# A hybrid encoder layer on one core: two barriers without GpSimd's drain, grouped roots and waits, other places for five loads, four warming products

## Chip, core and metric

One core of a Trainium2 chip runs the whole kernel. The metric is the device time of one execution in microseconds (us), the median of the runs.

## What is computed

The reference is one inference step of a single layer for two request groups that share the weights: 1024 prompt rows with 16 meta rows ahead of them, and 64 sample rows with a cache, 1104 rows of 1024 floats in all. Cut to what matters:

```python
hn = _rmsnorm(h, attn_norm)
z = hn @ w_in                                   # one projection for both head groups
q = einsum('bsc,chd->bshd', _rmsnorm(cq, q_norm), w_uq)
q_lat = einsum('bshn,chn->bshc', q[..., :64], w_uk)
o_mla = einsum('bshc,chv->bshv', attend(q_lat, q_rope, ckv, krope), w_uv)
o_hg, s_new = _hgrn2(hq, hf, hi, hg, lb, hg_gnorm, s0)   # gated recurrence, 4 heads
h = h + concat([o_mla, o_hg]) @ w_o
t = _rmsnorm(h, ffn_norm)
# top-1 of 4 groups, top-2 of its 4 experts; gates from two softmaxes
for e in range(16):
    y = y + gates[:, e] * ((silu(t @ w1[e]) * (t @ w3[e])) @ w2[e])
h = h + y
out = _rmsnorm(h, final_norm)                   # meta rows dropped
```

## The kernel before

All engines run one hand-written program each, tied by semaphores; no scheduler moves anything. Rows lie in nine tiles, eight of 128 and a last one with the 64 sample and 16 meta rows. Large products are made from float32 operands split into a high and a low part (`high`, `low`), three products for one.

The program has three phases. At the end of each, `end_phase` (line 327) lets TensorE (PE), VectorE (DVE), ScalarE (ACT) and GpSimd (POOL) drain, raise `phase_end` by one each, and wait for all four; SyncE (SP) waits for `phase_end` only at the head of attention and before it loads the final weights. At the end of the third phase DVE raises the semaphore itself (line 1821) and goes on with its first adds before it waits.

**Phase 0** is the input projection. SP stores its results by way of `stage` to DRAM; the twelve f stores (line 1945) are the last.

**Phase 1** is attention together with the recurrence, a list `STEPS` that every engine walks in the same order. `attention_loads` (line 668) is SP's part. It begins with the cache, `wuk`, `wuv` and `wuq`, waits for the stores of phase 0, and then loads f and q (`load_fq`, lines 674 and 675) and v and g (`load_vg`) of the first tile. The steps begin with the cached key tiles (`kb`), then `hs`, in which DVE makes the first k and q of the recurrence from f and q (lines 1114 and 1115), and then for each head a key product (`kn`, needs `wuk`), a key tile and a level of the recurrence (`h`, line 960 for the first two levels). `wuq` is wanted at the first `q` step, behind the seventh head. The phase ends with tile 7's norm: POOL makes the root (`rsqrt_mean`, lines 1956 and 1959: a multiply-add and a power, with a wait between them), DVE scales the row and makes the logits (line 1227).

**Phase 2** is the experts. DVE alone makes the routing tables (`moe_dve`, from line 1633 on) and at its end the token list (line 1735); PE helps with two products per step (lines 1542 to 1550). POOL then gathers the rows of a slot (line 1392), PE transposes them (line 1568), and 32 slots of 128 rows follow, each with a high and a low part of its expert's weights. A slot's result goes from `y_row` to `y_dram` by SP (lines 1349 and 1368).

**The end.** Every row has two results in `y_dram`. POOL fetches the first of each tile to `ya` in the last slots (`fetch_first`), waits for `phase_end` and the last y stores, and fetches the second to `yb` (line 1406). DVE adds the first results (line 1786) and then the second (line 1839); ACT squares and sums each row (line 1520); POOL makes one root for each tile; DVE multiplies by root and final weights into `y_out` (`finish`, line 1832, six buffers `FB`), running `LAG` = 5 tiles behind its second adds; SP stores (lines 1377 and 1379).

## Time and profile before

| | us |
|---|---|
| median of 3 runs | 1286.23 |
| lowest and highest of them | 1285.06, 1296.19 |
| profiled execution, its own time | 1288.34 |
| profiled execution, its span | 1286.4 |
| PE busy | 1104.2 (86%) |
| DVE busy | 734.0 (57%) |
| ACT busy | 519.3 (40%) |
| POOL busy | 376.3 (29%) |
| mean granted clock of PE, of full speed | 0.937 |
| DMA | 242.84 MB, mean 189 GB/s |

Attention begins at about 264 us, the router at 856, the first slot's products at 886, and the last slot's end at 1240. Times in the views are microseconds from the span's start. Lines are those of the kernel before. In a row of a stretch the busy time (and count) of PE, its weight loads, DVE, ACT and POOL stand behind the stretch's length. A bracket at a timeline row's end is the idle time of the engine before it and what released it; "issue" in the chain is time that the profile gives to no instruction; an engine's name with a q is its sequencer, DMA issues and drains among others. PE's float32 products show as two instructions each.

### The profile page before, as it was taken

What the parts mean: (1) busy time and instruction counts of PE and PEld (TensorE: products, weight loads), DVE (VectorE), ACT (ScalarE), POOL (GpSimd) and SP (SyncE); (2) the same over time, 40 slices, a digit from 0 to 9 for tenths busy, and PEclk for the clock granted to TensorE, in tenths of its full rate; (3) what the DMA queues carried; (4) which work ended last, traced back from release to release, by engine and by line L of the source; (5) the groups of instructions that cost most, each with busy time, mean ns of one, the idle gap of its engine ahead of it and who ended that gap; (6) DMA issues with size and microseconds to landing.
All of it is one profiled execution on the core that took longest, in us unless ns stands there. A gap on an engine that the chain in (4) does not pass through costs nothing.

```text
span 1286.4 us, 18334 instructions
## 1 busy us (share of the span) xinstructions
PE 1104.2 (86%) x5855; PEld 888.5 (69%) x5855; DVE 734.0 (57%) x1348; ACT 519.3 (40%) x935; POOL 376.3 (29%) x378
## 2 busy tenths in 40 slices
PE   5999999969878989899899999945889899898940
PEld 4898899945466777777777786734667777677730
DVE  4320510146656656656465654447776778777866
ACT  4434122123422222322323222305777778777713
POOL 2100400001621111101010101103565666666657
PEclk9999999978989899999999998976999999999985
DMA  7340141141787666574545453805987676776567
GB/s 268 95 152 1 58 136 48 48 105 43 261 268 279 220 214 216 209 247 162 197 148 197 148 181 139 294 33 196 328 284 258 225 260 229 252 237 213 221 220 262
DMA packets 105765, 242.84 MB, mean 189 GB/s; under 512 B 15248, under 2 KB 63840, under 8 KB 95456
## 3 DMA queue, kind: packets, MB, share of 16 engines
q0 software_dynamic: 23328, 122.17, 27.1%
q1 hardware_dynamic: 81600, 117.94, 27.0%
q10 hardware_dynamic: 768, 1.84, 0.4%
q8 instruction: 40, 0.66, 0.2%
q14 instruction: 29, 0.24, 0.1%
HBM read 243.31 MB, written 48.94 MB: 227 GB/s over the span
## 4 chain that ended last, share of the span: by engine, by line
PE 56%; DMA 11%; DVE 10%; issue 9%; ACT 6%; POOL 4%; SPq 2%; POOLq 1%; ACTq 0%; DVEq 0%
DMA below<-in_w 8%; PE ps L1007 6%; PE ps L879 4%; PE ps L897 4%; PE ps L2103 4%; PE ps L2105 4%; PE ps L2104 4%; PE ps L966 3%; DVE low L1761 3%; PE ps L1045 3%; PE ps L1046 3%; PE ps L1049 3%; PE ps L2098 3%; PE ps L2097 3%; PE ps L2099 2%
## 5 line engine op out<-in xcount | busy, mean ns | idle before, releaser
L1761 DVE TENSOR_TENSOR low<-below,high 128x1024 fp32r<-128x1024 f32 x128 | 192.1, 1547 | 72.9 <-ACT high L1459 59.7
L1429 POOL TENSOR_TENSOR low<-below,high 128x1024 fp32r<-128x1024 f32 x64 | 146.5, 2307 | 105.9 <-ACT high L1480 105.9
L1557 PE MATMUL ps<-high 128*128 128x512 f32 x384 | 157.8, 411 | 15.3 <-DVE low L1771 10.6
L1559 PE MATMUL ps<-high,low 128*128 128x512 f32 x384 | 152.5, 397 | 0.0
L1558 PE MATMUL ps<-low,high 128*128 128x512 f32 x384 | 152.1, 396 | 0.0
L1459 ACT ACTIVATE high<-below 128x1024 fp32r<-128x1024 f32 x128 | 129.4, 1052 | 44.0 <-DMA below<-in_w 43.9
L616 ACT ACTIVATE arena<-ps 128x512 f32<-128x512 f32 (+8 forms) x100 | 51.7, 527 | 190.7 <-PE ps L879 190.2
L879 PE MATMUL ps<-arena 128*128 128x128 f32 (+4 forms) x613 | 96.7, 282 | 12.1 <-ACT arena L859 3.4
L762 POOL DMA_DIRECT2D high<-wo_dram x34 | 18.8, 552 | 295.9 <-PE ps L1049 285.1
L1956 POOL TENSOR_SCALAR arena<-arena 128x1 f32<-128x1 f32 (+5 forms) x38 | 19.1, 502 | 275.5 <-ACT arena L837 118.8
L1557 PEld LDWEIGHTS ps<-high 128*128 128x128 f32 x384 | 73.7, 192 | 35.5 <-issue 18.5
L879 PEld LDWEIGHTS ps<-arena 128*128 128x128 f32 (+4 forms) x613 | 74.5, 153 | 26.7 <-issue 14.8
L897 PE MATMUL ps<-arena 128*128 128x64 f32 (+2 forms) x624 | 83.7, 269 | 10.8 <-ACT arena L616 4.5
L1007 PE MATMUL ps<-arena 96*128 96x512 f32 (+3 forms) x192 | 84.2, 552 | 6.3 <-ACT arena L853 6.3
L897 PEld LDWEIGHTS ps<-arena 128*128 128x128 f32 (+2 forms) x624 | 77.2, 190 | 16.6 <-ACT arena L616 8.9
L2103 PE MATMUL ps<-high 128*128 128x512 f32 (+3 forms) x216 | 84.1, 389 | 3.3 <-DVE low L2145 3.3
L853 ACT ACTIVATE arena<-ps,arena 80x320 f32<-80x320 f32 (+8 forms) x72 | 51.3, 713 | 87.6 <-DVE arena L1214 86.3
L1559 PEld LDWEIGHTS ps<-high,low 128*128 128x128 f32 x384 | 73.4, 191 | 16.3
L1558 PEld LDWEIGHTS ps<-low,high 128*128 128x128 f32 x384 | 73.9, 192 | 13.9
L2105 PE MATMUL ps<-high,low 128*128 128x512 f32 (+3 forms) x216 | 82.8, 384 | 0.0
L2104 PE MATMUL ps<-low,high 128*128 128x512 f32 (+3 forms) x216 | 82.8, 383 | 0.0
L1480 ACT ACTIVATE high<-below 128x1024 fp32r<-128x1024 f32 x64 | 65.1, 1054 | 5.5 <-DMA below<-in_w 5.4
(240 smaller groups left out, 2251.0 us busy)
## 6 DMA issues: line engine op xcount, KB each, us to landing
below<-in_w SPq DMA_DIRECT2D x256, 256.0 KB
high<-wo_dram POOLq DMA_DIRECT2D x36, 1024.0 KB, 5.3
low<-wo_dram POOLq DMA_DIRECT2D x36, 1024.0 KB, 7.7
below<-in_w POOLq DMA_DIRECT2D x64, 512.0 KB
y_dram<-arena SPq DMA_DIRECT2D x32, 512.0 KB, 6.4
arena<-in_x_prompt SPq DMA_DIRECT2D x15, 512.0 KB
below<-in_w_in SPq DMA_DIRECT2D x14, 512.0 KB, 7.8
out<-arena SPq DMA_DIRECT2D x9, 512.0 KB, 2.6
```

The source lines that it names most:

```text
L879: ins = pe.transpose(ps[0:width, 4 + g % 2, n * P:n * P + rows], src, ident[0:rows, 0:rows])
L897: ins = pe.matmul(ps[0:R, 6, hd * VD:(hd + 1) * VD], p_t[0:w, ip % 2, n, 0:R], v_rows[0:w, kb, hd * VD:(hd + 1) * VD], start=hd == 0 and g ...
L1007: ins = pe.matmul(ps[0:R, bank + n // 512, 0:m], q_t[0:QD, hd, 0:R], k_t[0:QD, hd, n:n + m], start=True, stop=True)
L1429: pool.tensor_tensor(w2_lo[s % UN][:, c], w2_in[:, c], w2_hi[s % UN][:, c].bitcast(F32), ALU.subtract).then_inc(s_w2lo, 1)
L1459: act.activation(chunk(w13_hi[j], c), chunk(w13_in, c), ACT.Copy).then_inc(s_w13hi, 1)
L1557: pe.matmul(out, x_hi, w_hi, start=start, stop=False)
L1558: pe.matmul(out, x_hi, w_lo, start=False, stop=False)
L1559: return pe.matmul(out, x_lo, w_hi, start=False, stop=stop)
L1761: dve.tensor_tensor(chunk(w13_lo[j], c), chunk(w13_in, c), chunk(w13_hi[j], c).bitcast(F32), ALU.subtract).then_inc(s_w13lo, 1)
L2103: pe.matmul(out, x_hi[:, kc, toks], wh[:, kc, 0:nn], start=kc == 0, stop=False)
L2104: pe.matmul(out, x_hi[:, kc, toks], wl[:, kc, 0:nn], start=False, stop=False)
L2105: ins = pe.matmul(out, x_lo[:, kc, toks], wh[:, kc, 0:nn], start=False, stop=kc == KC - 1)
```

## The change

It touches eight places.

1. Head of attention: `wuk` and `wuv` are loaded from ACT's queue, as ACT's first work in the phase; `wuq` goes behind v and g on SP's.
2. Second barrier: POOL raises `phase_end` by a memset of one float (`spare`) instead of a drain; DVE drains and raises it without waiting, and waits for all four only before it sets `seg`.
3. PE makes four products of the identity with 512 columns of the table behind the token-list products, into a PSUM bank that nothing reads.
4. Last barrier: POOL's drain becomes the same memset.
5. The final weights are loaded by SP when the last slot's first product is done, between the last two y stores, to an address that the last slot's weights leave free.
6. The fetches signal in groups: the first results in three (`FIRST`), the second in seven (`SECOND`, tiles 5 and 6 together and 7 and 8 together); DVE waits for a group.
7. The roots are made in four groups (`ROOTS`): tiles 0 to 3, 4 to 6, 7, 8.
8. Five output buffers instead of six; `finish` runs six tiles behind instead of five.

```diff
+WARM = 4
-    FB = 6
-    LAG = 5
+    FB = 5
+    LAG = 6
+    SECOND = [range(t, t + 1) for t in range(5)] + [range(5, 7), range(7, NT)]
+    FIRST = [range(0, 2), range(2, 5), range(5, NT)]
+    ROOTS = [range(0, 4), range(4, 7), range(7, 8), range(8, NT)]
@@ attention_loads (SP)
-        sp.dma_start(wuk, w_uk[0].rearrange("c h n -> c (h n)")).then_inc(s_wkv, 16)
-        sp.dma_start(wuv, w_uv[0].rearrange("c h n -> c (h n)")).then_inc(s_wkv, 16)
-        sp.dma_start(wuq, w_uq[0].rearrange("(c p) h n -> p c (h n)", p=P)).then_inc(s_wuq, 16)
         for slot in range(Z_STAGE):
             sp.wait_ge(s_stage[slot], 16 * len(range(slot, len(Z_SLOT), Z_STAGE)))
         load_fq(0)
         load_vg(0)
+        sp.dma_start(wuq, w_uq[0].rearrange("(c p) h n -> p c (h n)", p=P)).then_inc(s_wuq, 16)
@@ attention_act
+        act.dma_start(wuk, w_uk[0].rearrange("c h n -> c (h n)")).then_inc(s_wkv, 16)
+        act.dma_start(wuv, w_uv[0].rearrange("c h n -> c (h n)")).then_inc(s_wkv, 16)
@@ moe_loads (SP)
         for s in range(SLOT_TILES - 3, SLOT_TILES):
+            if s == SLOT_TILES - 1:
+                sp.wait_ge(s_mh, SLOT_TILES)
+                sp.dma_start(fin_b, final_norm.rearrange("(a n) -> a n", a=1).to_broadcast([P, D])).then_inc(s_fin_w, 16)
             store_y(s)
             sp.dma_start(y_dram[s * P:(s + 1) * P, :], y_row[:, s % UN, :]).then_inc(s_yst[s % UN], 16)
-        sp.wait_ge(phase_end, 12)
-        sp.dma_start(fin_b, final_norm.rearrange("(a n) -> a n", a=1).to_broadcast([P, D])).then_inc(s_fin_w, 16)
@@ moe_pool
-                ).then_inc(s_yab[t], 16)
+                ).then_inc(s_yb[of(SECOND, t)] if k else s_ya[of(FIRST, t)], 16)
-        end_phase(pool, 2)
+        pool.memset(spare, 0.0).then_inc(phase_end, 1)
+        pool.wait_ge(phase_end, 12)
-        for t in range(NT):
-            R = MOE_ROWS[t]
-            rsqrt_mean(y_stat[0:R, 1, t:t + 1], y_stat[0:R, 0, t:t + 1], D, s_ysq, s_yrs, t + 1)
+        for ts in ROOTS:
+            R = MOE_ROWS[ts[0]]
+            cols = slice(ts[0], ts[-1] + 1)
+            rsqrt_mean(y_stat[0:R, 1, cols], y_stat[0:R, 0, cols], D, s_ysq, s_yrs, ts[-1] + 1)
@@ moe_pe
         ins.then_inc(s_tokt, 1)
+        for n in range(WARM):
+            pe.matmul(ps[:, 5, :], tab[:, C_ID:C_ID + P], tab[:, C_ID:C_ID + 512], start=True, stop=True)
@@ moe_dve
+        dve.wait_ge(phase_end, 8)
         dve.memset(seg.rearrange("p (e t) -> p e t", e=NE)[:, :, 1:], 1.0)
-                dve.wait_ge(s_yab[t], 16)
+                dve.wait_ge(s_ya[of(FIRST, t)], 16 * len(FIRST[of(FIRST, t)]))
-            dve.wait_ge(s_yrs, t + 1)
+            dve.wait_ge(s_yrs, of(ROOTS, t) + 1)
-            dve.wait_ge(s_yab[t], 32)
+            dve.wait_ge(s_yb[of(SECOND, t)], 16 * len(SECOND[of(SECOND, t)]))
@@ program of POOL
         attention_pool(pool, rsqrt_mean)
-        end_phase(pool, 1)
+        pool.memset(spare, 0.0).then_inc(phase_end, 1)
+        pool.wait_ge(phase_end, 8)
@@ program of DVE
         attention_dve(dve, link)
-        end_phase(dve, 1)
+        dve.drain().then_inc(phase_end, 1)
```

How it moves instructions is shown at three places, in rows of each engine's program (line, operation, output and input, and the semaphores it waits for). First SP at the head of attention, before:

```order
L686 DMA arena<-in_cache_ckv 128x2x128 [waits phase_end]
L687 DMA arena<-in_cache_krope 128x2x32
L688 DMA arena<-in_w_uk 128x512
L689 DMA arena<-in_w_uv 128x512
L690 DMA arena<-in_w_uq 128x2x768
L674 DMA arena<-f_dram 128x4x80 [waits s_stage3,s_stage4,s_stage2,s_stage5,s_stage1,s_stage0]
L675 DMA arena<-q_dram 128x4x80
```

SP at the same place, of the changed kernel:

```order
L691 DMA arena<-in_cache_ckv 128x2x128 [waits phase_end]
L692 DMA arena<-in_cache_krope 128x2x32
L679 DMA arena<-f_dram 128x4x80 [waits s_stage3,s_stage4,s_stage2,s_stage5,s_stage1,s_stage0]
L680 DMA arena<-q_dram 128x4x80
L688 DMA arena<-v_dram 80x512
L689 DMA arena<-g_dram 80x512
L697 DMA arena<-in_w_uq 128x2x768
```

The three weight loads left the place in front of f and q; one of them stands behind g.

Second, POOL from its last first-result fetches to the roots, before (`arena<-y_dram` is a fetch, the rows behind them are the roots; the drain has no row, its place is in front of the wait for `phase_end`):

```order
L1406 DMA arena<-y_dram,arena 64x1024
L1406 DMA arena<-y_dram,arena 128x1024 [waits s_yst1,s_yst0,phase_end]
L1406 DMA arena<-y_dram,arena 128x1024 x7
L1406 DMA arena<-y_dram,arena 64x1024
L1956 TENSOR_SCALAR arena<-arena 128x1 [waits s_ysq]
L1959 TENSOR_TENSOR arena<-arena 128x1 [waits s_pool]
```

POOL at the same place, of the changed kernel:

```order
L1417 DMA arena<-y_dram,arena 64x1024
L1449 MEMSET arena 128x1
L1417 DMA arena<-y_dram,arena 128x1024 [waits s_yst1,s_yst0,phase_end]
L1417 DMA arena<-y_dram,arena 128x1024 x7
L1417 DMA arena<-y_dram,arena 64x1024
L1972 TENSOR_SCALAR arena<-arena 128x4 [waits s_ysq]
L1975 TENSOR_TENSOR arena<-arena 128x4 [waits s_pool]
L1972 TENSOR_SCALAR arena<-arena 128x3 [waits s_ysq]
L1975 TENSOR_TENSOR arena<-arena 128x3 [waits s_pool]
```

The memset is new, and a pair of root operations now covers four or three tiles; before, nine pairs of one tile each followed.

Third, DVE's last adds and finishes, before (line 1839 is a second add, line 1832 a finish):

```order
L1839 SCALAR_TENSOR_TENSOR arena<-arena 128x1024 [waits s_yab4,s_comb]
L1839 SCALAR_TENSOR_TENSOR arena<-arena 128x1024 [waits s_yab5,s_comb]
L1832 SCALAR_TENSOR_TENSOR arena<-arena 128x1024 [waits s_yrs,s_fin_w]
L1839 SCALAR_TENSOR_TENSOR arena<-arena 128x1024 [waits s_yab6,s_comb]
L1832 SCALAR_TENSOR_TENSOR arena<-arena 128x1024 [waits s_yrs]
L1839 SCALAR_TENSOR_TENSOR arena<-arena 128x1024 [waits s_yab7,s_comb]
```

DVE at the same place, of the changed kernel (line 1855 is a second add, line 1848 a finish):

```order
L1855 SCALAR_TENSOR_TENSOR arena<-arena 128x1024 [waits s_yb4,s_comb]
L1855 SCALAR_TENSOR_TENSOR arena<-arena 128x1024 [waits s_yb5,s_comb] x2
L1848 SCALAR_TENSOR_TENSOR arena<-arena 128x1024 [waits s_yrs,s_fin_w]
L1855 SCALAR_TENSOR_TENSOR arena<-arena 128x1024 [waits s_yb6,s_comb]
L1848 SCALAR_TENSOR_TENSOR arena<-arena 128x1024 [waits s_yrs]
L1855 SCALAR_TENSOR_TENSOR arena<-arena 64x1024 [waits s_yb6,s_comb]
```

The first finish moved behind the add of tile 6, and the adds of tiles 5 and 6 wait for one semaphore.

## Rows read from the trace of the kernel before

**Rows 1.** Chain of waits, 225 to 312 us (start, length, what).
```profile
263.45 0.32 SPq L1945
...
266.49 0.60 SPq L674
267.15 7.25 DMA arena<-q_dram
```

**Rows 2.** Timeline of PE, 262 to 300 us (start, length, work, [idle before]).
```profile
275.51 2.07 PE L960 MATMUL ps<-arena 128*128 128x256 f32 x4 [3.60 <-DVE arena L1115]
...
281.12 1.03 PE L960 MATMUL ps<-arena 128*128 128x256 f32 x4
```

**Rows 3.** DMA issues, 248 to 275 us (count, KB each, us to landing).
```profile
arena<-in_w_uq SPq DMA_DIRECT2D x1, 768.0 KB, 6.9
f_dram<-arena SPq DMA_DIRECT2D x4, 184.0 KB, 1.9
```

**Rows 4.** Issues of line 675, the q loads of attention.
```profile
DMA to landing us min/median/max: 3.5/5.5/7.3
```

**Rows 5.** Stretches, head of attention (last three: PEclk, DMA share, GB/s).
```profile
277.00:279.00 2.00, 2.00 (x5) 0.47 (x4) 1.41 (x4) 0.00 (x0) 0.00 (x0) 0.50 0.34 7
```

**Rows 6.** Chain of waits, 828 to 900 us.
```profile
848.02 7.89 POOLq L329
...
877.31 4.95 DMA arena<-hn_dram,arena
```

**Rows 7.** Timeline of all engines, 846 to 893 us.
```profile
850.49 0.24 DVE L1227 SCALAR_TENSOR_TENSOR arena<-ps,arena 128x20 f32<-128x20 f32 x1 [0.47 <-PE ps L1062]
855.94 0.19 DVE L1633 TENSOR_REDUCE arena<-arena 128x9 f32<-128x36 f32 x1 [5.21 <-POOLq L329]
...
863.46 0.17 DVE L1677 MEMSET arena<- 128x128 f32 x1
...
882.39 1.94 PE L1568 MATMUL ps<-arena 128*128 128x128 f32 x8 [6.41 <-DMA arena<-hn_dram,arena]
```

**Rows 8.** Chain of waits, 1215 to 1290 us.
```profile
1240.22 9.11 issue
...
1250.10 0.94 POOL arena L1406
```

**Rows 9.** Issues of line 1368, the last three y stores.
```profile
L1368 SPq DMA_DIRECT2D y_dram<-arena x3: 332/333/354, 1228.2 to 1241.0; - x3
...
DMA to landing us min/median/max: 5.6/6.0/6.8
```

**Rows 10.** Stretches, behind the last slot.
```profile
1242.00:1244.00 2.00, 0.00 (x0) 0.00 (x0) 2.00 (x3) 0.00 (x0) 0.00 (x0) 0.84 1.01 350
```

**Rows 11.** DMA issues, 1240 to 1250 us.
```profile
arena<-in_final_norm SPq DMA_DIRECT2D x1, 512.0 KB, 4.8
```

**Rows 12.** Timeline of POOL, 1240 to 1285 us.
```profile
1256.32 1.64 POOL L1406 DMA_INDIRECT arena<-y_dram,arena  x1 [0.31 <-issue]
1258.26 1.35 POOL L1406 DMA_INDIRECT arena<-y_dram,arena  x1 [0.30 <-issue]
...
1269.41 1.47 POOL L1959 TENSOR_TENSOR arena<-arena 128x1 f32<-128x1 f32 x1
...
1274.99 0.55 POOL L1959 TENSOR_TENSOR arena<-arena 128x1 f32<-128x1 f32 x1
```

**Rows 13.** Timeline of DVE, 1217 to 1290 us.
```profile
1241.02 8.45 DVE L1786 SCALAR_TENSOR_TENSOR arena<-arena 128x1024 f32<-128x1024 f32 x7
...
1279.57 1.28 DVE L1832 SCALAR_TENSOR_TENSOR arena<-arena 128x1024 f32<-128x1024 f32 x1 [0.72 <-POOL arena L1959]
1281.57 1.28 DVE L1832 SCALAR_TENSOR_TENSOR arena<-arena 64x1024 f32<-64x1024 f32 x1 [0.71 <-POOL arena L1959]
```

**Rows 14.** DMA issues, 1258.25 to 1258.45 us: the fetch of tile 6.
```profile
arena<-y_dram,arena POOLq DMA_INDIRECT x1, 6.2
```

**Rows 15.** Issues of line 1377, the output stores.
```profile
DMA to landing us min/median/max: 2.6/2.6/3.1
```

More of the change, by code:

```diff
@@ L308, in hybrid_layer @@
     r = Region(moe_free[1][1] + KC * 2 * FF)
+    fin_b = r.take(D)
     y_out = r.take(FB, D)
-    fin_b = r.take(D)
     y_sq = r.take(D)
@@ L313, in hybrid_layer @@
     assert r.at <= moe_free[2][0]
+    spare = Region(arena_floats - 4).take(1)
     h1_dram = nc.dram_tensor("h1_dram", [T, D], F32).ap()
@@ L1285, in hybrid_layer @@
     s_res = sem("s_res")
-    s_yab = [sem(f"s_yab{i}") for i in range(NT)]
+    s_yb = [sem(f"s_yb{i}") for i in range(len(SECOND))]
+    s_ya = [sem(f"s_ya{i}") for i in range(len(FIRST))]
     s_comb = sem("s_comb")
@@ L1295, in hybrid_layer, with of @@
     assert EARLY == SLOT_TILES - 4 and EARLY % UN == 0
+    def of(groups, t):
+        return next(n for n, ts in enumerate(groups) if t in ts)
     def uses(j):
```

## The prediction

> **What bounds the kernel now.** I read the chain of waits first, over the whole span and then in three stretches around the edited places, and asked at each place which wait ends last. After that the timelines of single engines gave the duration of every instruction named, and the issue views gave the time from a DMA's issue to its landing. The kernel has no single bound: the chain passes from TensorE to a weight load, to VectorE, and at both barriers to GpSimd. So the edits must be priced place by place, and what one place gives is kept only because all later work starts on events and not at fixed times.
>
> At the head of attention the reader is to see that SP sends five loads before the two small ones that the first scan step needs, and that TensorE then stands for 3.60 us [rows 1, 2]. At the second barrier VectorE has finished its last tile and stands for 5.21 us until GpSimd's drain is over [rows 6, 7]. At the end GpSimd stands in its drain again, 9.11 us in the chain [rows 8], and after that the nine roots go one by one between VectorE's long operations [rows 12, 13].
>
> **A, the head of attention.** Before, SP issues the f load at 266.49 and the q load at 267.15, and q lands 7.25 us later, at 274.40 [rows 1]; VectorE's two operations bring TensorE's product at 275.51, 1.1 us behind the landing [rows 2]. Three loads go out of the way: w_uk and w_uv to ACT's queue, w_uq (768 KB, 6.9 us to landing) behind the g load [rows 3]. SP must still wait for the last f store, issued at 263.45 and landed 1.9 us later, at 265.35 [rows 1, 3]. So f goes at 265.4 and q at 266.05. How long q then takes is bounded by the fastest of the nine such loads, 3.5 us, and by the 7.25 us of before [rows 1, 4]. I take 4.5, nearer the fast end, since the large load is now behind it, while 512 KB of w_uk and w_uv still move beside it. That is 270.55, and with 1.1 us the product could start at 271.65. TensorE itself is free at 275.51 - 3.60 = 271.91 [rows 2]. Its last work before that hangs on the cache loads, which now share the DMA with the two loads of ACT; 512 KB at the 350 GB/s of a full stretch are 1.5 us [rows 10], so the delay lies between 0 and 1.5, and I take 0.5. Start 272.4, gain 3.1 us; bounds 1.1 (q as slow as before) and 3.6.
>
> TensorE works there at the lower of its two levels, 1.2 GHz: the granted clock was 0.50 in 277 to 279, and two products of 256 columns (four instructions in the trace) take 2.07 us at 275.51 but 1.03 at 281.12 [rows 2, 5]. With less standing ahead of it the clock may rise earlier relative to the work. At most half of the 5.6 us between those two rows can be won, 2.8, at least nothing; I take 1.0. **A = 4.1 us, between 1.1 and 6.4.** ACT's two issues hide behind the cache loads; w_uq is wanted only after seven head steps; neither is priced. If that cover were gone, two issues on ACT cost about the 0.66 us each that lie between two issues on SP [rows 1].
>
> **B, the second barrier.** VectorE ends its last tile at 850.73 and starts the router at 855.94, released by GpSimd's drain of 7.89 us [rows 6, 7]. GpSimd now sends its signal by a small memset, and VectorE does not wait at all before the memset that stands at 863.46 [rows 7]. I keep 0.1 us for VectorE's own drain: **B = 5.1 us, between 4.7 and 5.2.** It is whole, because the chain runs from here through VectorE alone to the token list and the gather at 877.31 [rows 6]. What is late next: the gather, which moves forward with the token list; the rows that it reads are stored at the barrier, well ahead of it.
>
> **C, four warming products.** They stand between the token-list products and the first transposes, in front of which TensorE idles 6.41 us waiting for the gather [rows 7]. The trace has no such product; the nearest row is the pair of 256-column products, 2.07 us at the lower level, 1.03 at the higher [rows 2]. Four of 512 columns are thus 4.1 to 8.3 us. If the clock rises under them they fit, and the transposes (1.94 us at the lower level [rows 7]) take half, a gain of about 0.97. If it never rises they end 1.9 us late. Slot 0's own products would also be shorter, but the chain goes past them through VectorE and the weight loads, so I count nothing. **C = 0.9 us, between -1.9 and 1.0.**
>
> **D, the end.** Without the drain, the second fetches wait for the last y store: issued at 1241.0, 6.0 us to landing, 1247.0 [rows 9]. Before, the first fetch started at 1250.10, 0.77 us behind the end of the drain at 1249.33 [rows 8]; so the new start would be 1247.8. But the final weights, 512 KB, now go ahead of that store on SP's queue while the DMA is full (1.01 busy, 350 GB/s) [rows 10, 11]: up to 1.5 us, I take 0.8. Start 1248.6, gain 1.5; bounds 0.8 and 2.3.
>
> The fetches lose their quiet place. The first adds (seven in 8.45 us, 1.21 each, from 1241.02 [rows 13]) now wait for their last four tiles together and reach to about 1252, so some three fetches run beside them. Beside adds two fetches took 1.64 and 1.35 us, alone one took 0.94 [rows 8, 12]: at most 2.1 us in all, I take 0.8. Against it stand the 512 KB that no longer move among the fetches; I take 0.4. Net -0.4, between -2.1 and 0.4.
>
> Then the tail. Before, the last operation ends at 1281.57 + 1.28 = 1282.85, 32.75 us behind the first fetch [rows 8, 13]. After, tiles 5 and 6 are waited for together; tile 6's fetch starts 8.16 us behind the first and lands 6.2 us later [rows 12, 14], at 14.4. From there VectorE has thirteen operations (four adds, nine finishes) at 1.21, 15.7 us, and 0.1 for the end of the last: 30.2. The gain is 2.5 us, and it comes from the roots: a root takes 0.55 us alone, 1.47 beside a VectorE operation [rows 12], and the single roots made the last finishes come at 2.0 us. Grouped, tiles 4 to 6 have their root about 3 us ahead of the finish that wants it, and the last tile about as much. The five output buffers: the ninth finish wants the fourth store, which starts 4.7 us earlier and takes 2.6 to 3.1 [rows 15]; covered. **D = 1.5 - 0.4 + 2.5 = 3.6 us, between 1.2 and 5.2.**
>
> Here a rule can be weighed. The rows show a fetch lengthened by 0.4 to 0.7 us beside VectorE's two-input operations [rows 8, 12]. The Trainium skill, SBUF — State Buffer, section "SBUF: two separate sides", says that such a VectorE operation and a GpSimd one hold the shared port pair by turns, whole instructions long, and that descriptors of GpSimd's DMAs can't be written meanwhile. By the rule each of the three fetches would be held to the end of an add, and the sum below would be 10.9 us; by the rows it is 13.7.
>
> **Sum.** 4.1 + 5.1 + 0.9 + 3.6 = 13.7 us. The profiled execution's span of 1286.4 becomes 1272.7. The median of the runs shown, 1286.23, lies 0.17 below that span, so the time is 1272.5. All low bounds give 5.1 (1281.1), all high ones 17.8 (1268.4).
>
> **Rivals.** First, the transfers give little: q takes its 7.25 us again and the end yields its lower bound, 1.1 + 5.1 + 0.9 + 1.2 = 8.3, 1277.9. For it: the same bytes move in the same stretch; against it: the 3.5 us of a quiet load [rows 4]. Chance 0.20.
>
> Second, the fetches are held by whole adds: three times 1.21 instead of 0.8 makes D 0.8 and the sum 10.9, 1275.3. Against it: the 1.64 and 1.35 above. Chance 0.07. It is the rule just named.
>
> Third, the drain's time isn't the drain's: GpSimd has 8 to 9 us of tidying that comes back in the memset. At the second barrier it would end at 855.9, still before VectorE's new wait at 863.46 - 5.1 = 858.4, so B stands. At the end the fetches start at 1250.10 as before, with quiet: D = 2.5 + 0.4, the sum 13.0, 1273.2. Chance 0.08.
>
> Fourth, slower than before: TensorE's clock. Work that falls into a lower-level stretch takes twice as long (2.07 against 1.03 [rows 2]). If the shifted waits leave TensorE at the lower level for more than 27.4 us of product time in attention or the expert slots than before, half of that, 13.7 us, eats the gain; 30 us give 1287.5. Against it: the change shortens waits in front of TensorE and adds none. Chance 0.04.
>
> **How the numbers follow.** My forecast holds 0.61, with 1269 to 1276 as its own range. About 1% (12.9 us, 1273.4) is what a measurement of this kernel can tell from no change. Three quarters of the forecast and half of the third rival lie below 1273.4, which makes 0.50 for faster; 0.03 of the fourth rival is slower; the rest, 0.47, is within 1%. The range 1268 to 1280 takes in the first three rivals.
>
> **What would show it.** Right: TensorE's first scan product about 3 us earlier behind the barrier; the router starting within 0.3 us of VectorE's last tile; transposes of slot 0 near 1 us; fetches starting 7 to 8 us behind the last y store's issue; the last six finishes 1.2 us apart. Wrong: q landing 7 us behind its issue, a memset of many us on GpSimd, the first fetches at 1.8 us or more, a finish that waits for an output store, or slots of the expert phase longer than before, by which an early gain is given back.

## The result, and the profile after

| | before | changed |
|---|---|---|
| median of 20 runs, one chip | 1290.34 us | 1280.66 us |
| range of these runs | 1285.06 to 1296.19 | 1275.5 to 1287.4 |
| ratio, 95% interval | 1 | 0.9928 [0.9910, 0.9947] |
| profiled execution, its span | 1286.4 us | 1275.5 us |

The change saves 0.72%, 9.3 us by the ratio: within 1%, where 13.7 us and 1272.5 us were forecast, and 0.66 us above the range of 1268 to 1280. The three runs shown before the prediction had a median of 1286.23; twenty runs of the same kernel have 1290.34. So about 4 of the 8 us by which the time was missed are the base from which the prediction subtracted, and about 4 are the sum that it subtracted. The experiments are on the sum.

**The head of attention.** SP's queue in the timeline of the changed kernel, head of attention (start, length, work):

```profile
262.91 0.43 SPq L691 DMA_DIRECT2D arena<-in_cache_ckv  x1
263.39 0.50 SPq L692 DMA_DIRECT2D arena<-in_cache_krope  x1
264.86 0.60 SPq L679 DMA_DIRECT2D arena<-f_dram  x1
265.51 0.62 SPq L680 DMA_DIRECT2D arena<-q_dram  x1
...
267.30 0.43 SPq L697 DMA_DIRECT2D arena<-in_w_uq  x1
```

The q load's issue in the DMA view (KB, us to landing), and TensorE there:

```profile
arena<-q_dram SPq DMA_DIRECT2D x1, 160.0 KB, 3.2
```

```profile
266.91 1.12 PE L884 MATMUL ps<-arena 128*128 128x128 f32 x4 [3.79 <-DMA arena<-in_cache_krope]
...
271.70 1.91 PE L965 MATMUL ps<-arena 128*128 128x256 f32 x4
...
276.50 1.03 PE L965 MATMUL ps<-arena 128*128 128x256 f32 x4
```

The f and q loads go 1.6 us earlier than in [rows 1], and q lands 3.2 us behind its issue where 4.5 was forecast. The wait of 3.60 us in front of the first scan product [rows 2] is gone: that product starts at 271.70 instead of 275.51 without idle time, and the pair of such products that takes 1.03 us, at full speed, starts at 276.50 instead of 281.12. What ends last is now the cache load, 3.79 us ahead of the transposes of line 884.

**The second barrier.** VectorE and then GpSimd in the timeline of the changed kernel:

```profile
848.96 0.24 DVE L1232 SCALAR_TENSOR_TENSOR arena<-ps,arena 128x20 f32<-128x20 f32 x1 [0.47 <-PE ps L1067]
849.34 0.19 DVE L1648 TENSOR_REDUCE arena<-arena 128x9 f32<-128x36 f32 x1
```
```profile
847.06 0.09 POOL L2000 MEMSET arena<- 128x1 f32 x1
```

The router follows VectorE's last tile by 0.14 us, where 5.21 us stood [rows 7]. The memset that took the drain's place costs 0.09 us against the drain's 7.89 [rows 6]. But VectorE's last tile itself ends only 1.53 us earlier than before, although the pair at full speed came 4.6 us earlier: in this profile attention gave back three.

**The warming products,** TensorE in the timeline of the changed kernel:

```profile
869.30 5.43 PE L1567 MATMUL ps<-arena 128*128 128x512 f32 x8
875.71 1.06 PE L1583 MATMUL ps<-arena 128*128 128x128 f32 x8 [0.97 <-DMA arena<-hn_dram,arena]
878.30 0.47 PE L1572 MATMUL ps<-high 128*128 128x512 f32 x1 [1.53 <-ACT high L1480]
```

They take 5.43 us, fit into the wait, and the transposes of slot 0 fall from 1.94 us [rows 7] to 1.06. Behind slot 0's first group of products TensorE waits for VectorE, in the changed kernel and in the kernel before:

```profile
888.80 0.44 PE L1630 MATMUL ps<-arena 128*128 128x128 f32 x2 [3.94 <-DVE arena L1818]
```
```profile
896.36 0.44 PE L1615 MATMUL ps<-arena 128*128 128x128 f32 x2 [1.11 <-DVE arena L1802]
```

**The end.** SP's queue in the timeline of the changed kernel, then VectorE, then GpSimd:

```profile
1227.09 0.33 SPq L1381 DMA_DIRECT2D y_dram<-arena  x1
1227.47 0.42 SPq L1379 DMA_DIRECT2D arena<-in_final_norm  x1
1231.60 0.33 SPq L1381 DMA_DIRECT2D y_dram<-arena  x1
```
```profile
1230.83 0.69 DVE L1792 COPY arena<-ps 128x512 f32<-128x512 f32 x1 [0.80 <-PE ps L1574]
1231.66 3.68 DVE L1802 SCALAR_TENSOR_TENSOR arena<-arena 128x1024 f32<-128x1024 f32 x3
1241.01 4.91 DVE L1802 SCALAR_TENSOR_TENSOR arena<-arena 128x1024 f32<-128x1024 f32 x4 [5.67 <-DMA arena<-y_dram,arena]
...
1256.09 2.48 DVE L1855 SCALAR_TENSOR_TENSOR arena<-arena 128x1024 f32<-128x1024 f32 x2 [1.24 <-DMA arena<-y_dram,arena]
...
1263.27 8.45 DVE L1848 SCALAR_TENSOR_TENSOR arena<-arena 128x1024 f32<-128x1024 f32 x7
```
```profile
1230.85 0.11 POOL L1449 MEMSET arena<- 128x1 f32 x1
1241.31 1.81 POOL L1417 DMA_INDIRECT arena<-y_dram,arena  x1 [10.34 <-DMA y_dram<-arena]
1243.42 0.95 POOL L1417 DMA_INDIRECT arena<-y_dram,arena  x1 [0.30 <-issue]
1244.67 0.94 POOL L1417 DMA_INDIRECT arena<-y_dram,arena  x1 [0.30 <-issue]
```

GpSimd is free at 1230.96, but its first second fetch starts at 1241.31: 10.34 us of waiting for the last y store, where it stood 9.88 us before, 9.11 of them in the drain [rows 8]. That store is on the chain of waits of the changed kernel with

```profile
1231.60 8.92 DMA y_dram<-arena
```

8.92 us, where the stores of before landed in 5.6 to 6.8 [rows 9]. Measured from VectorE's last eviction of slot results (the copy of line 1792 at 1230.83, which takes them out of PSUM), the first second fetch comes 10.5 us later. Before, that copy stood at 1240.19 and the fetch at 1250.10 [rows 8], 9.9 us later:

```profile
1240.19 0.69 DVE L1776 COPY arena<-ps 128x512 f32<-128x512 f32 x1 [0.79 <-PE ps L1559]
```

One wait took the place of another. What the end still gained is its tail: 30.4 us from the first second fetch to VectorE's last end instead of 32.75, with seven finishes in 8.45 us and no wait for a root [rows 12, 13].

The program has one more drain of GpSimd, at its very end (line 2202; line 2185 before). In the rows of that line, with the duration in ns, it reads so before and in the changed kernel:

```profile
L2185 POOLq DRAIN  x1: 1393/1393/1393, 1280.9 to 1280.9; - x1
```
```profile
L2202 POOLq DRAIN  x1: 8806/8806/8806, 1265.8 to 1265.8; - x1
```

It ends 0.8 us behind GpSimd's last root operation before, and 7.3 us behind it in the changed kernel. So the drain that left the last barrier is paid there. It ends at 1274.65, 0.2 us ahead of the last output store's landing at 1274.85, and therefore costs nothing here.

### The profile page after: what moved, and what is told of

It reads as the page before. It is cut to its first block, busy times and chain, and to the rows that moved or that the text cites. A ratio compares the mean times of both kernels' runs of the same rounds, so it can differ in the third digit from the quotient of the medians.

```text
span 1275.5 us, 18341 instructions
## 1 busy us (share of the span) xinstructions
PE 1109.5 (87%) x5863; PEld 890.7 (70%) x5863; DVE 737.8 (58%) x1348; ACT 518.4 (41%) x935; POOL 372.9 (29%) x370
## 4 chain that ended last, share of the span: by engine, by line
PE 61%; DVE 10%; DMA 9%; issue 9%; ACT 7%; POOL 1%; SPq 1%; POOLq 1%; DVEq 0%; ACTq 0%
DMA below<-in_w 6%; PE ps L1012 6%; PE ps L884 4%; PE ps L902 4%; PE ps L2120 4%; PE ps L2121 4%; PE ps L2122 4%; PE ps L971 3%; PE ps L1050 3%; DVE low L1777 3%; PE ps L1051 3%; PE ps L1054 3%; PE ps L2115 3%; PE ps L2114 3%; PE ps L2116 3%
## 5 line engine op out<-in xcount | busy, mean ns | idle before, releaser
L1777 DVE TENSOR_TENSOR low<-below,high 128x1024 fp32r<-128x1024 f32 x128 | 196.5, 1582 | 67.5 <-ACT high L1472 56.4
L1472 ACT ACTIVATE high<-below 128x1024 fp32r<-128x1024 f32 x128 | 129.1, 1052 | 44.7 <-DMA below<-in_w 44.7
L1972 POOL TENSOR_SCALAR arena<-arena 128x1 f32<-128x1 f32 (+6 forms) x33 | 12.2, 370 | 277.2 <-ACT arena L842 117.9
```

Of the source, the lines that this page charges most:

```text
L1472: act.activation(chunk(w13_hi[j], c), chunk(w13_in, c), ACT.Copy).then_inc(s_w13hi, 1)
L1777: dve.tensor_tensor(chunk(w13_lo[j], c), chunk(w13_in, c), chunk(w13_hi[j], c).bitcast(F32), ALU.subtract).then_inc(s_w13lo, 1)
```

## The experiments

Two questions were open: what gave back the head's gain in attention, and what held the last y store. Three kinds of numbers are used below: the ratio of the times to the kernel before, measured beside it on the same chip; the start of a named instruction against the same instruction in the first profile of before (minus is earlier); and, for the end, the stretch from VectorE's last eviction of slot results to the end of the span. The profiles of eighteen executions go into them.

### The head: the changed kernel without it, and the kernel before with it alone

```diff
 # head as before (this version); the other one has the lines of the change
+        sp.dma_start(wuk, ...); sp.dma_start(wuv, ...); sp.dma_start(wuq, ...)   # ahead of f and q
-        sp.dma_start(wuq, ...)      # behind load_vg(0)
-        act.dma_start(wuk, ...); act.dma_start(wuv, ...)
```

> The changed kernel with the head of attention as before (five loads ahead of f and q on SP, none on ACT). Theory: what the new head wins is mostly given back inside attention, where TensorE stands at the lower granted clock for longer; VectorE's last tile of attention ends within 2 us of the changed kernel's 849.2 and the time is 1280.5 to 1282.5. Rival: the give-back is an accident of the one profiled execution, and the head is worth its 3 to 4 us on the median: 1284 to 1285.

Measured: 1282.81 us (12 runs), ratio 0.9931 [0.9906, 0.9956]; VectorE's last tile of attention at 852.63, 3.7 us later than in the changed kernel's profile. The time lies between the two forecasts.

> The kernel before with the new head of attention alone. Both: the first scan product starts 3 to 4 us earlier than before. Theory (given back in attention): the time is 0.5 to 2 us below the kernel before. Rival (kept on the median): 3 to 4.5 us below.

Measured: 1287.77 us, ratio 0.9982 [0.9958, 1.0006]. The first scan product came 3.9 us earlier, but the last tile 6.8 us earlier: attention was shorter than before, where the theory wanted it longer. By the tile both runs speak for the rival, by the times theory and rival are not told apart. So the changed kernel was profiled again, unedited:

> The changed kernel once more, nothing edited, for a second profiled execution. In its first one TensorE stood 65.9 us at the lower granted clock between 285 and 850 us, against 57.9 in the kernel before, and half of the difference, 4.0 us, is what the head's gain lost inside attention. Theory (accident of one execution): the five profiles with other edits lay between 49.4 and 61.4, so this one falls anywhere in 49 to 66, VectorE's last tile of attention ends 2 to 7 us ahead of before, and the time of the runs is 1280 to 1282 again. Rival (the shifted head brings it): 64 to 68 us again, and that tile 1 to 2 us ahead.

Measured: 1278.89 us, ratio 0.9902 [0.9878, 0.9926]; 61.9 us at the lower clock, and the last tile at 849.7, 0.8 us ahead of before. The clock time fell into the theory's span, the tile stayed at the rival's. The stretch from 285 to 850 us, in which all these kernels run the same attention, reads so in before, in the changed kernel and in the one with the head alone (PE, PEld, DVE, ACT and POOL busy, then the granted clock, DMA share, GB/s):

```profile
285.00:850.00 565.00, 519.04 (x3017) 401.46 (x3017) 331.94 (x868) 164.13 (x405) 86.61 (x141) 0.95 0.56 197
```
```profile
285.00:850.00 565.00, 519.49 (x3001) 401.99 (x3001) 328.51 (x865) 162.02 (x401) 87.98 (x142) 0.94 0.56 196
```
```profile
285.00:850.00 565.00, 510.77 (x3000) 396.29 (x2998) 328.69 (x865) 162.03 (x401) 88.02 (x141) 0.96 0.56 197
```

The number of instructions is nearly the same, but TensorE is busy for 519 us at a clock of 0.94 to 0.95 and for 511 us at 0.96 (with the head alone the last 6 us of the stretch are already the router's). Summed from the granted clock in the traces, the time at 1.2 GHz in this stretch is 58.0, 65.9 and 49.3 us. To fix how much of the head's gain survives, two more profiles without the new head were taken: before once more, and the best version found below with the old head.

> The kernel before once more, nothing edited, for a second profiled execution. Both: VectorE's last tile of attention within 2.5 us of the first execution's 850.5, with 52 to 62 us at the lower granted clock between 285 and 850 us.

Measured: the last tile 1.1 us later than in the first profile, 58.0 us at the lower clock.

> The version with the final weights behind the last y store and six first-result fetches ahead of the last split, with the head of attention as before. To be read beside the same version with the new head, on the same chip. Theory (the head's 4 us are kept but for about 1.5 that the clock takes back in attention): 2 to 3.5 us slower than with the new head; VectorE's last tile of attention 1.5 to 3.5 us later on the mean of all profiles. Rival (given back whole): within 1 us.

Measured: 1282.25 us, ratio 0.9926 [0.9901, 0.9951]; the same version with the new head had 1278.54 us, ratio 0.9902 [0.9880, 0.9923], beside it: 3.7 us by the medians, though the intervals overlap. All eighteen profiles together:

| mean, from and to | 12 with the new head | 6 without it |
|---|---|---|
| first scan product (275.51 before) | -3.5 us, -4.3 to -2.6 | -0.7 us, -1.5 to +0.3 |
| second pair of scan products (281.12 before) | -4.9 us, -5.7 to -4.1 | -0.9 us, -1.5 to 0 |
| VectorE's last tile of attention (850.49 before) | -2.2 us, -6.8 to -0.3 | +0.8 us, -0.7 to +2.4 |
| time at 1.2 GHz between 285 and 850 us | 60.4 us, 49.3 to 65.9 | 58.2 us, 54.8 to 61.4 |

The head is worth 2.8 us at the first scan product, 4.0 us at the pair at full speed, and 2.9 us at the end of attention, with a standard error of 0.8. The earlier start is kept; what the pair showed on top of it, from the lower clock's shorter stretch, is not seen there any more. The 1.1 us between pair and end are half of the 2.3 us that TensorE stood longer at the lower clock, but these 2.3 us have a standard error of 1.8, so it is not shown that the new head causes them. What is shown is the scatter. Over the eighteen profiles the length of attention and its time at 1.2 GHz go together (correlation 0.88, 0.38 us of length for each us), and the first profile of the changed kernel was the one with the most, 65.9 us. The timed runs point the same way: of the twenty of the changed kernel the slowest, 1287.4 us, had a mean granted clock of 0.937, the quickest, 1275.5 us, 0.945.

### The second barrier alone

```diff
-        end_phase(pool, 1)
+        pool.memset(spare, 0.0).then_inc(phase_end, 1)
+        pool.wait_ge(phase_end, 8)
-        end_phase(dve, 1)
+        dve.drain().then_inc(phase_end, 1)
+        dve.wait_ge(phase_end, 8)      # in the router, ahead of the memset of seg
```

> The kernel before with the new second barrier alone (GpSimd signals by a memset, VectorE's wait moved behind the router). Theory: the drain's wait is gone whole, the router starts within 0.3 us of VectorE's last tile, the time is 4.5 to 5.5 us below the kernel before. Rival: GpSimd has that work to do anyway and it comes back ahead of the token list or the gather: 0 to 1 us below.

Measured: 1285.92 us, ratio 0.9953 [0.9933, 0.9974], 6.0 us. VectorE in the timeline of this kernel:

```profile
850.16 0.24 DVE L1229 SCALAR_TENSOR_TENSOR arena<-ps,arena 128x20 f32<-128x20 f32 x1 [0.77 <-PE ps L1064]
850.54 0.19 DVE L1635 TENSOR_REDUCE arena<-arena 128x9 f32<-128x36 f32 x1
```

The wait is gone whole, and the token list comes 5.4 us earlier than before. In all profiles with this barrier the step from the last tile to the router is 5.07 or 5.08 us shorter, without scatter. The rival falls; neither of the two drains that follow in this kernel is lengthened (8.4 us behind GpSimd's last operation at the last barrier against 9.0 before, 0.8 at the program's end as before).

### The closing alone

The kernel before with the new end: memset for drain, groups of fetches and roots, final weights ahead of the last y store; head, second barrier and TensorE's queue as before.

> The kernel before with the new end alone (no drain there, roots in groups, final weights ahead of the last y store). Theory: the stretch from VectorE's last eviction of slot results to the end of the span is 1.2 to 2.0 us shorter than before, and the time 1 to 2.5 us below. Forecast of the prediction for this part: 3.6 us below.

Measured: 1288.92 us, ratio 0.9992 [0.9969, 1.0014], which is 1.0 us and does not exclude 3.6. The end is 44.75 us long against 46.16 and 45.50 in the two profiles of before. The store is on the chain of this kernel with

```profile
1240.10 8.45 DMA y_dram<-arena
```

the first second fetch comes 10.0 us behind the last eviction (9.9 in both profiles of before). By the profiles the end of the change is worth about 1 us, not 3.6, and most of what is missing is missing ahead of that fetch.

### The final weights behind the last y store

```diff
-            if s == SLOT_TILES - 1:
-                sp.wait_ge(s_mh, SLOT_TILES)
-                sp.dma_start(fin_b, ...).then_inc(s_fin_w, 16)
             store_y(s)
             sp.dma_start(y_dram[...], y_row[...]).then_inc(s_yst[s % UN], 16)
+        sp.dma_start(fin_b, ...).then_inc(s_fin_w, 16)      # behind the loop
```

> The changed kernel with one move: the final weights (512 KB) are loaded behind the last y store on SP's queue instead of ahead of it. Theory: the weights held the store back; without them it lands about 6 us after its issue instead of 8.9, the last first-result fetches land earlier too, the first second fetch starts 6.6 to 7.6 us behind the store's issue instead of 9.7, and the time falls by 2 to 3 us, from 1280.7 to about 1278. Rival: the store waits for the first-result fetches, whose bytes fill the DMA either way; it lands 8 to 9 us after its issue and the time stays at 1280 to 1281.

Measured: 1278.74 us (6 runs), ratio 0.9912 [0.9878, 0.9945]. The chain of this kernel has the store with

```profile
1234.79 6.71 DMA y_dram<-arena
```

and the first second fetch starts at 1242.29, 7.5 us behind the store's issue (9.7 in the changed kernel). VectorE's wait before its last four first adds falls from 5.67 to 1.31 us. Once more, beside the changed kernel on the same chip:

> The version with the final weights behind the last y store once more, beside the changed kernel on the same chip. Theory: the last y store is followed by the first second fetch 7 to 8 us after its issue (9 to 10 in the changed kernel), and the time is 1.5 to 2.5 us below the changed kernel's of this call. Rival: the 7.5 us of the first look was luck; the same 9 to 10 us and the same time.

Measured: 1276.35 us (1274.9 to 1278.0), ratio 0.9882 [0.9860, 0.9903], 2.5 us below the changed kernel's 1278.89 beside it; the store takes 6.33 us on the chain. The end is 42.6 to 42.8 us long in the two profiles, 44.6 to 44.8 in three of the changed kernel. Over all seven profiles with the load ahead of it on SP's queue the store takes 8.2 to 8.9 us on the chain, 8.45 on the mean; over three with the load behind it 6.3 to 6.7, 6.44 on the mean. The load costs the last store 2.0 us.

Whether that is the queue or the bytes, the same load on ACT's queue is to tell:

```diff
+        act.wait_ge(s_mh, SLOT_TILES)
+        act.dma_start(fin_b, ...).then_inc(s_fin_w, 16)      # ahead of ACT's last eviction
```

> The changed kernel with the final weights' load at the same place in time but on ACT's queue instead of SP's. Theory (the queue: what stands ahead on SP's queue holds the last y store): the store is free of it, the first second fetch comes 7.5 to 8.5 us behind VectorE's last eviction of slot results, as with the load behind the store, and the time is 1.5 to 2.5 us below the changed kernel. Rival (the bytes: 512 KB on the shared DMA engines, whichever queue they come from): 9.5 to 10.5 us, as in the changed kernel, and its time.

Measured: 1278.24 us, ratio 0.9900 [0.9883, 0.9917]. ACT's queue in the timeline of this kernel, and the store on its chain:

```profile
1231.96 0.35 ACTq L1523 DMA_DIRECT2D arena<-in_final_norm  x1
```
```profile
1237.10 7.82 DMA y_dram<-arena
```

With 7.82 us the store lies between the two, nearer to the load ahead of it on its own queue; the first second fetch comes 9.4 us behind the last eviction, 7.8 to 8.3 without the load. So 1.4 of the 2.0 us remain when the load comes from another queue: they are not the queue's order but the bytes, which take 8.0 us to land beside four first-result fetches and the store. The other 0.6 us are not shown to be the queue's, since the place in time is not the same: SP sends the load behind the y store ahead of it, 4.1 us ahead of the last one in all seven profiles, while ACT sent it 5.1 us ahead, and there is one profile of it. The Trainium skill, Trainium Kernel Development and Optimization, section "Key Constraints", says that the DMAs of SP, ACT and GpSimd run on the same 16 engines and interleave, so that a second queue saves only issue time; the trace agrees so far that the load still costs the store 1.4 us from ACT's queue. The time does not tell the two placings apart: its ratio lies below the changed kernel's, as the theory wanted, but the intervals overlap.

### Roots one by one

```diff
-    ROOTS = [range(0, 4), range(4, 7), range(7, 8), range(8, NT)]
+    ROOTS = [range(t, t + 1) for t in range(NT)]
```

> The changed kernel with the nine roots taken one by one again. Theory: from the first second fetch to VectorE's last operation's end it takes 32 to 33 us instead of 30.4, with the last finishes 2.0 us apart instead of 1.2. Rival: the groups of fetches and output buffers make the gain; 30 to 31 us.

Measured, in one execution: 33.4 us from the first second fetch to VectorE's last end, as the theory wanted, but not where it wanted it. VectorE at the end of this kernel, and of the changed one's second profile:

```profile
1256.14 2.48 DVE L1855 SCALAR_TENSOR_TENSOR arena<-arena 128x1024 f32<-128x1024 f32 x2 [3.24 <-DMA arena<-y_dram,arena]
...
1263.33 7.25 DVE L1848 SCALAR_TENSOR_TENSOR arena<-arena 128x1024 f32<-128x1024 f32 x6
1271.28 1.28 DVE L1848 SCALAR_TENSOR_TENSOR arena<-arena 64x1024 f32<-64x1024 f32 x1 [0.71 <-POOL arena L1975]
```
```profile
1258.90 2.48 DVE L1855 SCALAR_TENSOR_TENSOR arena<-arena 128x1024 f32<-128x1024 f32 x2 [2.86 <-DMA arena<-y_dram,arena]
...
1266.08 8.45 DVE L1848 SCALAR_TENSOR_TENSOR arena<-arena 128x1024 f32<-128x1024 f32 x7
```

From the adds of tiles 5 and 6 to the end it is 16.4 us with single roots and 15.6 with groups. The groups save VectorE 0.8 us, one wait of 0.71 for the last root; the six finishes ahead of it are 1.2 us apart with single roots too. The finishes now lag six tiles behind the adds instead of five, which leaves time for single roots; that the lag does it is argued, since no run undid it alone. The rest of the 33.4 lies in the nine fetches, which here took 13.2 us from first to last start, against 11.3 to 12.3 in the three profiles of the changed kernel: scatter, not roots.

To the end of the span the roots weigh more. The end is 49.4 us long here against 44.6 to 44.8 in the changed kernel, and 2.5 us of that lie behind VectorE's last operation: 6.21 us instead of 3.75. GpSimd ends its last root at 1271.25, 1.3 us ahead of VectorE's end (4.4 us in the first profile of the changed kernel), and its drain at the program's end follows:

```profile
L2202 POOLq DRAIN  x1: 7867/7867/7867, 1270.7 to 1270.7; - x1
```

It ends at 1278.53, 7.3 us behind the last root as in the changed kernel, but 3.0 us behind the landing of the last output store, and so the span ends with it. Without a drain at the last barrier the roots must be done early enough for the last drain to hide; the groups see to that.

### Without the warming products

```diff
-WARM = 4
+WARM = 0
```

> The changed kernel without the four warming products. Theory: the first transposes behind the gather take 1.9 us instead of 1.1, but the chain of slot 0 passes through VectorE and the weight loads, so that 15 us later TensorE stands within 0.7 us of where the changed kernel stands relative to the token list; the time is that of the changed kernel within 1 us. Rival (the prediction's term C): the 0.9 us stay, and the time is 0.9 us higher.

Measured: 1280.32 us, ratio 0.9924 [0.9901, 0.9946]. TensorE in the timeline of this kernel:

```profile
877.51 1.94 PE L1583 MATMUL ps<-arena 128*128 128x128 f32 x8 [6.99 <-DMA arena<-hn_dram,arena]
880.98 0.77 PE L1572 MATMUL ps<-high 128*128 128x512 f32 x1 [1.53 <-ACT high L1480]
```

> The version with the final weights behind the last y store, without the warming products. Theory: as without them in the changed kernel, the same time within 1 us, and the first second fetch 7.5 to 8.5 us behind VectorE's last eviction of slot results. Rival: 0.9 us above the version with them.

Measured: 1277.96 us, ratio 0.9915 [0.9885, 0.9944], transposes 1.94 us again, first second fetch 7.8 us behind the last eviction. Over all profiles slot 0's first product stands 1.0 us earlier behind the token list with the warming products (11 profiles against 7), and so it is 10 us later, behind TensorE's wait for VectorE. By the 41st product of the slots, 16 us behind the first, the two groups stand alike (0.9 and 0.8 us later than before). In between TensorE works at the lower granted clock for 3.4 to 6.9 us in all eleven with the warming products, and in three of the seven without (a product of 512 columns takes 0.63 us there, 0.39 at full speed). But that is no end either: by the 61st product, 6 us on, the warmed ones are 0.7 us ahead again, by the 145th level. By the last eviction the group with them is 1.3 us ahead, with a standard error of 0.7. Whether they are worth nothing or 1 us stays open: by the ratios against the mean of their counterparts (0.9918 and 0.9897) the two versions without them are 0.8 and 2.3 us slower, each inside its interval.

### A version that ends sooner than both

With the weights behind the store, what still shares the DMA with it are the first-result fetches of tiles 5 to 8. One of them can go ahead of GpSimd's last weight split, which has time to spare:

```diff
 # with the final weights behind the last y store
-                fetch_first(range(5))
-        fetch_first(range(5, NT))
+                fetch_first(range(6))
+        fetch_first(range(6, NT))
```

> The version with the final weights behind the last y store, and with six first-result fetches instead of five ahead of GpSimd's last weight split, so that fewer of their bytes move beside the last y store. Theory: VectorE's wait before its last first adds goes, the store lands 0.3 to 0.8 us sooner, the split that comes 1.25 us later still ends ahead of the last slot's products; the time is 0 to 0.8 us below the version with the weights moved. Rival: TensorE waits for the later split, 0.5 to 1.3 us above it.

Measured: 1276.78 us, ratio 0.9905 [0.9881, 0.9928]. The chain of this kernel has the store with

```profile
1232.97 5.34 DMA y_dram<-arena
```

VectorE waits 0.37 us before its last first adds, the first second fetch starts at 1239.10, 6.9 us behind the last eviction, and the end is 41.6 us long. TensorE waits for VectorE before the last slot's products, 1.31 us as with five fetches, and not for the later split. Beside the changed kernel on one chip:

> The changed kernel once more, nothing edited, beside the version with the final weights moved and six fetches. Theory: 9 to 13 us below the kernel before, and 3 us above that version.

> The version with the final weights behind the last y store and six first-result fetches ahead of the last split, once more. Theory: the end behind VectorE's last eviction of slot results is 3 us shorter than in the changed kernel (41.6 against 44.7), and so is the time. Rival: the end is shorter, but the time is the same within 1 us, because TensorE waits for the later split.

Measured: changed kernel 1279.89 us (5 runs), ratio 0.9923 [0.9897, 0.9948]; this version 1278.54 us, ratio 0.9902 [0.9880, 0.9923]. The end was 43.1 us in this profile and 41.1 in the one with the old head, 41.9 on the mean of three, against 44.7 in the changed kernel: 2.8 us. In the time it is less than the 3 us expected: 1.4 us between these two medians, and 1.8 us between the mean of this version's two ratios, 0.9904, and of the changed kernel's three, 0.9918. The intervals overlap, so the trace shows this gain and the times only point the same way. The sixth fetch is not told by the times from the placing of the weights alone.

## Why the prediction was right and where it was wrong

Of the signs that it named, the earlier scan product, the router at once behind VectorE's last tile, transposes near 1 us and the last finishes 1.2 us apart all came. Two came on the wrong side: the second fetches 9.7 us behind the last y store's issue instead of 7 to 8, and, in the first profile, an early gain given back.

Two steps failed. The largest is the base, 4.1 us, a term to which the prediction gave no uncertainty. In the sum it is the first term of D, the start of the second fetches, which lost 0.4 us where it was to gain 1.5.

**The base.** The sum was taken off the median of three runs, 1286.23, and the text set that beside the span of the profiled execution, 0.17 lower. The execution's own time was 1288.34, 2 us above its span. Twenty runs showed 1290.34. With 13.7 off that, the time would have been 1276.6, still 4.1 us short, but a range as wide around it would have held the measured time. Three runs between 1285.06 and 1296.19 did not carry a base to within 4 us, and the range ended at 1280 although the sum of the low bounds gave 1281.1.

**A, forecast 4.1 us: right where it is made, partly kept.** At the first scan product 3.8 us in the first profile and 2.8 on the mean, against 3.1 forecast; at the pair at full speed 4.6 us and 4.0, with the stretch at the lower clock shorter as supposed, 10.2 us instead of 13.7. By the end of attention 2.9 us are left on the mean, 1.5 in the first profile: what the loads won is kept, the 1.0 us for the clock (1.2 at the pair) is not there any more. The prediction said that what one place gives "is kept only because all later work starts on events"; TensorE's lower clock lengthens the work itself, and its stretches fell differently in every profile. The fourth rival named this mechanism and gave it 0.04 at 27 us; it was there at the size of 8 us of lower clock in one profile; the 2 us on the mean are not clear of the scatter, which has both signs.

**B, forecast 5.1 us: right,** 5.07 in every profile. The third rival, the drain's time coming back in the memset, is wrong in its place: the memsets took 0.09 and 0.11 us. Its premise, that the drain is work that has to be done anyway, holds for the last barrier: there the time came back in the drain at the program's end, 7.3 us behind GpSimd's last operation instead of 0.8, beside the finishes and hidden by 0.2 us. No forecast had this, and that it cost nothing is luck. The part alone made 6.0 us in the time, with 5.1 inside its interval.

**C, forecast 0.9 us: right at its place, open behind it.** The warming products took 5.43 us of the 4.1 to 8.3, the transposes 0.88 us less. 16 us behind slot 0's first product nothing was left, 6 us on 0.7 us were, so that its worth stays open. That slot 0's shorter products go past the chain was right: its last product stood 2.9 us earlier with the warming products, the one behind the wait for VectorE 1.0.

**D, forecast 3.6 us: about 0.8.** Its first term fails, and it is the step of the sum that costs the prediction most. Measured from the last eviction, the first second fetch comes 10.0 us behind it in six profiles with the new end and 9.6 in four with the old: a loss of 0.4 where a gain of 1.5 was forecast. With the weights behind the store it is 8.0, a gain of 1.6, where 2.3 were priced for a store without hindrance. The 512 KB were priced at 0.8, at most 1.5 us, from the 350 GB/s of a full stretch [rows 10], and they cost the store 2.0 us. The DMA does not reach that rate there: between the load's issue and the store's landing the seven profiles moved 257 to 275 GB/s, and at that rate 512 KB are 1.9 to 2.0 us. The kernel before moved 280 GB/s over the same stretch, from 4.1 us ahead of its last y store's issue to the landing, which would have given 1.9 us. The last four first-result fetches suffered too: VectorE waited 5.67 us for them where the forecast, adds that reach to 1252, has about 2.5, and that cost nothing only because the store came later still.

The second term was larger than forecast: tile 6's fetch landed 15.3 us behind the first fetch's start on the mean of six profiles with the new end, 14.7 in the first of them, where 14.4 were read off the trace before: 0.9 us lost, where 0.4 were counted. The second rival, fetches held by whole adds, is not borne out: within VectorE's adds from 1241.01 to 1245.92 three fetches took 1.81, 0.95 and 0.94 us. The rule of the Trainium skill, SBUF — State Buffer, section "SBUF: two separate sides", read as the prediction reads it, would have lengthened all three; the rows show one. (The section of the Trainium skill names the lock by a VectorE operation with two inputs only against a GpSimd operation that reads SBUF, and the descriptors that can't be written for another mode of VectorE.)

Second and third term together, 2.1 us, were measured at 2.3 in the first profile and 1.4 on the mean (31.1 us from the first second fetch to VectorE's end in six profiles with the new end, 32.5 in four with the old). From the landing of tile 6's fetch on VectorE took 15.7 us, as forecast. The reason given for it was half wrong: the grouped roots give VectorE 0.8 us, and the order of adds and finishes, which the change also moved, is left with the rest, which no run shows alone. To the end of the span, the whole end is 44.8 us long against 45.6 on the mean: D is 0.8.

**The sum by what was measured.** 2.9 (A at the end of attention) + 5.1 (B) + 0 to 1.3 (C) + 0.8 (D) is 8.8 to 10.1 us, against 9.3 [6.8, 11.6] in the first measurement of the times. The expert slots, from the token list to the last eviction, scatter by 1.8 us (standard deviation of the eighteen profiles) on top, so that the agreement is no finer than that.

## What to carry over

A wait that is removed shows the one that stood behind it: before pricing "start after the drain" as "start after the store", ask what else is put on the DMA in the same few microseconds, and price its bytes whole, at the rate that this very stretch reaches, 280 GB/s here and not 350. A load that nobody needs for 20 us belongs behind the store for which everybody waits. A drain that is taken out can come back in the next one: look at the program's last drain before calling its time saved. A base of three runs that lie 11 us apart needs a width of its own in the range. And a gain early in a long stretch of TensorE work is to be read at the end of that stretch in several profiles, since the granted clock can move the end by more than the gain.

## What was not expected of the hardware

In attention the same 3000 product instructions took TensorE 511 to 519 us busy in single executions, for no difference in attention's program but its head, and the time at 1.2 GHz between 285 and 850 us lay between 49 and 66 us. Among the twelve profiles with the same head the end of the phase moved by 6.5 us. How much of the scatter of the timed runs this is was not measured, since a timed run has only its mean clock.

A drain of GpSimd was 7.9 us at the second barrier [rows 6] and 9.1 at the end [rows 8]. The same signal behind a memset of one element a partition came in 0.09 and 0.11 us. The drain at the second barrier did not come back where it alone was taken out. The one at the last barrier did: in thirteen of the fourteen profiles with the new end the program's last drain ended 7.3 us behind GpSimd's last operation, in the other, with the drain kept at the second barrier, 6.8 us, and in the four with the old end 0.8 us. What GpSimd does in that time no run shows.
